# A one-layer hybrid decoder step: first-norm rows moved behind the mix, the projection split at the pool's chunks, one product moved to GpSimd and one square to ScalarE

## The chip, the cores and the metric

The kernel runs on the 8 cores of one Trainium2 chip. Each core has one prompt sequence of 2048 tokens and 16 sample sequences of 8 tokens, and all cores run the same program on their own data. The metric is the device time of one execution in microseconds (us), taken on the slowest core, and compared as the median of several executions.

## What is computed

Per token row of 1024 values (weights are shared by all rows):

```
h  = rmsnorm(x, norm1_g);  z = h @ w_in;  zx, zg, zp = split(z, 512)
xc = causal_conv4(zx);  r = sigmoid(xc @ wa + ba);  i = sigmoid(xc @ wx + bx)
a  = exp(-8 * r * softplus(-lam));  b = sqrt(1 - a*a) * (i * xc)
hl[t] = a[t] * hl[t-1] + b[t]                      (recurrence over time)
mixed = concat(hl * gelu(zg), pool(zp) @ pool_w * pool_scale)
x  = x + mixed @ w_out
u  = rmsnorm(x, norm2_g) @ ffn_up;  gate, val = split(causal_conv3(u), 3072)
x  = x + (gelu(gate) * val) @ ffn_down;  y = rmsnorm(x, final_g)
```

The states (last rows of the convolutions, of the pool and of the recurrence) are outputs too.

## The kernel before

**Tiling and stages.** The 2176 tokens of a core are 17 row tiles of 128 (rows 0 to 16 below; row 3 is the sample tile). Three stages follow each other: the mixing stage (first norm, w_in, convolution, gates, recurrence, pool, w_out, second norm), the up stage (72 steps of ffn_up with its convolution, Gelu and product) and the down stage (17 tiles of ffn_down and the last norm).

**Segments.** The mixing stage is cut in time into five segments k = 0 to 4 of 512, 448, 448, 448 and 320 tokens. `N1_OF[k]` are the rows that segment k needs after the first norm (k = 2: 8, 9, 10; k = 3: 11 to 14; k = 4: 15, 16), `O_OF[k]` the rows whose mix is complete with segment k (k = 0: 0 to 3; 1: 4 to 6; 2: 7 to 10; 3: 11 to 13; 4: 14 to 16). Channels of the recurrence lie on the partitions, in four chunks c = 0 to 3 of 128.

**Order of work.** Every engine has its program written out by hand as a loop over k; engines meet only at semaphores, and each runs its own list in order. In loop k:

- TensorE (PE): `w_in_mm` for the four zx chunks, `zp_all` (pool input and its band matrices), `gates_mm` and the four zg chunks of `w_in_mm`, then `w_out_mm(k - 1, j)`, the projection of the rows of the segment before. PSUM banks are numbered in the order of use, and a bank's next user waits for its last reader.
- VectorE (DVE): `taps(k)` (convolution), `cast(k)`, `recurrence(k - 1)` in two halves, `f1(k)`, second norm of a left row, first norm (`n1_xn`) of rows `n1[2:]`, then the adds `x1_add` and second norms `n2_xn` of the projected rows, and at the end of the loop `n1_xn` for the first two rows of `N1_OF[k + 2]`. In loop 1 the first two rows of `N1_OF[2]` (8 and 9) are normed between `cast` and `recurrence`.
- ScalarE (ACT): `conv_id`, pool evictions, `gates` (Tanh), `gz_out` (Gelu), `decay` (Exp), `n2_sq`, `root` (Sqrt), sums of squares for the norms. Exp, Sqrt and Tanh/Gelu need a table load at each change.
- GpSimd (POOL): `squares` (a*a), `rstd1` and `rstd2` (the norms' powers of 1 x 128 values), weight loads with cast.
- SyncE (SP): loads, stores of x1, and the transposes `turn_n1` and `turn_n2` that put a normed row into H, the transposed operand of the matmuls. Rows 0 to 7 are transposed on PE instead.

**recurrence(k).** For a pair of chunks: the product `f` of `ti` (gated input) and `a2` (root) by 0.5, the scan, the copy of its last column, and the mix `H = a2 * gz` in bf16, which signals `v_mix`. `w_out_mm(k, j)` waits for the mix of all four chunks (`v_mix >= 4k + 4`), then runs 8 chunks per half of the output: four of H, four of the pool (`mixP`).

**Chain of a first-norm row.** ACT square sum, POOL `rstd1`, DVE `n1_xn`, SP `turn_n1`, then PE `w_in_mm`. The normed row lies in two buffers `xn1`, so from row 10 on `n1_xn(j)` waits until the transpose of row j - 2 has landed (`h1T`):

```
if j >= N1_PE + 2:
    q.wait_ge(s["h1T%d" % (j % 2)], h1_landed(j - 2)[j % 2])
```

Lines: every ACT instruction is recorded at L979 (the helper `act`). DVE: L1217 `n1_xn`, L1223 `x1_add`, L1232 `n2_xn`, L1249 `taps`, L1278 `cast`, L1284 `f1`, L1292 the product f, L1310 scan, L1323 mix, L1375 taps of the up stage. POOL: L651 `squares`, L596/L598 norms. PE: L790 w_in, L801 gates, L827/L837 band, L874 projection, L890/L896 up, L958 down. SP: L492 `turn_n1`, L487 `turn_n2`.

## Time and profile before

| | before |
|---|---|
| median of 3 runs | 771.13 us (771.08 to 771.73) |
| the profiled execution's own time | 769.0 us |
| its span (core 7, the slowest) | 767.4 us; the others 763.2 to 766.7 |
| PE, DVE, ACT, POOL busy | 92%, 65%, 48%, 32% of the span |
| mean granted TensorE clock | 0.986 to 0.993 of full speed |

The span is the time from the first to the last instruction of the core. A busy share is an average over the three stages, which have different limits, so a change inside the mixing stage has to be read from that stage's stretches. The page also cuts the span into 40 slices of 19.2 us, with each engine's busy tenths:

```profile
PE   1888898979699899999999999999999999999995
PEld 1343343435344455555555555555554444444442
DVE  2648679786898888878887878887884042222222
ACT  4499778775754555555545555555552011111011
```

The first 13 slices are the mixing stage, slices 14 to 30 the up stage, the rest the down stage.

### The profile page before, as it was taken

How to read it: one execution, taken by the hardware profiler on the slowest of the kernel's cores; microseconds unless marked ns; L12 is line 12 of the kernel's file. 1: busy time of each engine (PE TensorE's matmuls, PEld its weight loads, DVE VectorE, ACT ScalarE, POOL GpSimd, SP SyncE). 2: the span in 40 equal slices, each digit the busy share in tenths (PEclk: the TensorE clock that was granted, in tenths of full speed). 3: DMA queues.
4: the chain of work that ended last, by engine and by line, in shares of the span. 5: the costliest groups of instructions: out<-in, count | busy, mean ns of one | idle time of the engine just before them, and what ended most of it. 6: DMA issues, size and time to landing. Idle time of an engine off the chain costs nothing.

```text
span 767.4 us, 11377 instructions; the slowest of 8 cores (763.2 to 767.4 us)
## 1 busy us (share of the span) xinstructions
PE 709.1 (92%) x3720; PEld 354.4 (46%) x3720; DVE 497.3 (65%) x733; ACT 370.9 (48%) x605; POOL 245.2 (32%) x263
## 2 busy tenths in 40 slices
PE   1888898979699899999999999999999999999995
PEld 1343343435344455555555555555554444444442
DVE  2648679786898888878887878887884042222222
ACT  4499778775754555555545555555552011111011
POOL 5053123404144345525534434433435010000000
PEclk9999899999999999999999999999999999999998
DMA  9998385919995166236144134044038653233321
GB/s 202 179 298 148 107 182 145 226 27 156 230 243 153 50 83 83 27 58 82 18 67 56 11 45 56 4 53 56 2 56 165 125 184 113 87 111 111 109 83 55
DMA packets 77161, 81.41 MB, mean 106 GB/s; under 512 B 31247, under 2 KB 61583, under 8 KB 77086
## 3 DMA queue, kind: packets, MB, share of 16 engines
q0 software_dynamic: 35472, 24.55, 25.9%
q1 hardware_dynamic: 41630, 56.13, 25.4%
q8 instruction: 30, 0.49, 0.3%
q14 instruction: 29, 0.24, 0.1%
HBM read 79.30 MB, written 19.32 MB: 129 GB/s over the span
## 4 chain that ended last, share of the span: by engine, by line
PE 68%; DVE 10%; issue 8%; ACT 5%; DMA 5%; POOL 2%; DVEq 0%; SPq 0%; ACTq 0%; POOLq 0%
PE ps L896 33%; PE ps L958 20%; PE ps L890 9%; PE ps L874 4%; ACT sb_arena L979 4%; DMA sb_H<-ffn_down 3%; DVE sb_arena L1310 3%; DMA sb_xa<-xp 1%; DVE sb_arena L1375 1%; PE ps L790 1%; DVE sb_arena L1249 1%; DVE sb_arena L1217 1%; ACT L979 1%; DVE sb_arena L1292 1%; DVE sb_arena L1232 1%
## 5 line engine op out<-in xcount | busy, mean ns | idle before, releaser
L1375 DVE SCALAR_TENSOR_TENSOR sb_arena<-ps,sb_vecs,sb_arena 128x832 f32<-128x832 f32 (+4 forms) x384 | 284.7, 773 | 63.8 <-ACT sb_arena L979 53.6
L896 PE MATMUL ps<-sb_H,sb_xa 128*128 128x418 bf16 (+1 forms) x1536 | 274.6, 339 | 2.5 <-DMA sb_H<-sb_arena 2.5
L979 ACT ACTIVATE sb_arena<-ps,sb_vecs 128x512 f32<-128x512 f32 (+3 forms) x164 | 151.1, 924 | 158.3 <-PE ps L896 134.8
L896 PEld LDWEIGHTS ps<-sb_H,sb_xa 128*128 128x128 bf16 x1536 | 150.2, 98 | 125.2 <-issue 3.3
L979 ACT ACTIVATE sb_arena<-sb_arena 128x832 f32<-128x832 f32 (+5 forms) x126 | 102.8, 831 | 191.0 <-DVE sb_arena L1431 158.2
L641 POOL TENSOR_TENSOR sb_arena<-sb_arena 128x832 bf16<-128x832 f32 (+1 forms) x72 | 125.0, 1736 | 192.2 <-ACT sb_arena L979 152.7
L596 POOL TENSOR_SCALAR sb_stats<-sb_stats 128x1 f32<-128x1 f32 x51 | 17.3, 338 | 249.3 <-ACT sb_arena L979 249.0
L890 PE MATMUL ps<-sb_H,sb_xa 128*128 128x512 bf16 x384 | 86.6, 379 | 0.0
L1431 DVE TENSOR_TENSOR sb_arena<-ps,sb_arena 128x1024 f32<-128x1024 f32 x17 | 20.8, 1224 | 93.5 <-PE ps L958 93.5
L958 PE MATMUL ps<-sb_arena 128*128 128x512 bf16 x340 | 78.9, 379 | 0.0
L958 PE MATMUL ps<-sb_H,sb_arena 128*128 128x512 bf16 x340 | 78.0, 379 | 0.8 <-DMA sb_H<-ffn_down 0.8
L790 PE MATMUL ps<-sb_H,sb_arena 128*128 128x451 bf16 (+4 forms) x320 | 63.4, 353 | 5.5 <-ACT sb_arena L979 2.5
L979 ACT ACTIVATE sb_arena<-ps 128x32 f32<-128x32 f32 (+7 forms) x160 | 51.2, 338 | 14.3 <-PE ps L813 9.6
L890 PEld LDWEIGHTS ps<-sb_H,sb_xa 128*128 128x128 bf16 x384 | 37.6, 98 | 43.7
L958 PEld LDWEIGHTS ps<-sb_H,sb_arena 128*128 128x128 bf16 x340 | 33.2, 98 | 41.1 <-issue 1.2
L958 PEld LDWEIGHTS ps<-sb_arena 128*128 128x128 bf16 x340 | 33.3, 98 | 40.1
L1434 DVE SCALAR_TENSOR_TENSOR sb_arena<-sb_arena,sb_stats,sb_xa 128x1024 f32<-128x1024 f32 x17 | 21.8, 1284 | 42.7 <-POOL sb_stats L598 42.7
L790 PEld LDWEIGHTS ps<-sb_H,sb_arena 128*128 128x128 bf16 x320 | 31.0, 99 | 35.0 <-issue 9.9
L874 PE MATMUL ps<-sb_arena,sb_H 128*128 128x512 bf16 x136 | 37.5, 401 | 8.9 <-DVE sb_H L1323 6.4
L651 POOL TENSOR_TENSOR sb_arena<-sb_arena 128x448 f32<-128x448 f32 (+2 forms) x20 | 20.0, 1023 | 63.2 <-ACT sb_arena L979 63.2
L874 PE MATMUL ps<-sb_arena 128*128 128x512 bf16 x136 | 36.9, 396 | 0.0
L958 PE MATMUL ps<-sb_xa,sb_arena 128*128 128x512 bf16 x136 | 34.9, 379 | 0.0
(79 smaller groups left out, 504.1 us busy)
## 6 DMA issues: line engine op xcount, KB each, us to landing
sb_xa<-ffn_up POOLq DMA_DIRECT2D x24, 512.0 KB, 10.9
x1s<-sb_arena SPq DMA_DIRECT2D x17, 512.0 KB, 5.0
sb_arena<-x1s SPq DMA_DIRECT2D x17, 512.0 KB, 4.1
y<-sb_arena SPq DMA_DIRECT2D x17, 512.0 KB, 2.9
sb_xa<-xp SPq DMA_DIRECT2D x16, 512.0 KB, 7.4
sb_arena<-xp SPq DMA_DIRECT2D x16, 512.0 KB, 5.0
sb_arena<-ffn_down POOLq DMA_DIRECT2D x5, 512.0 KB, 14.3
sb_arena<-w_in POOLq DMA_DIRECT2D x2, 1024.0 KB, 24.9
```

The source lines that it names most:

```text
L641: e.tensor_tensor(out=actT[:, pr, c0:c0 + L], in0=acc_u[u % NACC][:, 0, 0:L], in1=acc_u[u % NACC][:, 1, 0:L], op=ALU.mult).then_inc(s["p_g ...
L651: e.tensor_tensor(out=a2[c][:, 0:L], in0=tr[c][:, 0:L], in1=tr[c][:, 0:L], op=ALU.mult).then_inc(s["p_a2"], 1)
L790: ins = e.matmul(bk[:, 0:L + h], lhsT=w_in_bf[:, kc, m * 128:(m + 1) * 128], rhs=H[:, kc, col - h:col + L], start=(kc == 0), stop=(kc == 7))
L874: ins = e.matmul(bk[:, half * 512:half * 512 + 512], lhsT=at, rhs=w_out_bf[:, kc, half * 512:half * 512 + 512], start=(kc == 0), stop=(kc ...
L890: ins = e.matmul(bk, lhsT=wt[:, kc, :], rhs=H[:, kc, 0:512], start=(kc == 0), stop=(kc == 7))
L896: ins = e.matmul(bk[:, SLOT_AT + n0 * i:SLOT_AT + n0 * i + UP_N[i]], lhsT=wt[:, kc, :], rhs=H[:, kc, c0 + n0 * i:c0 + n0 * i + UP_N[i]], s ...
L958: ins = e.matmul(bk[:, half * 512:half * 512 + 512], lhsT=actT[:, c, j * 128:(j + 1) * 128], rhs=wd_of(c, half), start=(c == 0), stop=(c = ...
L979: return e.activation(out=out, in_=in_, func=func, **kw)
L1310: e.tensor_tensor_scan(out=a2[c][:, 0:L], data0=tr[c][:, 0:L], data1=ti[c][:, 0:L], initial=0.0 if k == 0 else oh[:, c, 0:1], op0=ALU.mult ...
L1375: e.scalar_tensor_tensor(out=o_, in0=i_, scalar=vcol(V_FCW, a * 48 + ch), in1=o_, op0=ALU.mult, op1=ALU.add).then_inc(s["v_ut"], 1)
L1431: e.tensor_tensor(out=xr[j % 3], in0=two_of(("down", j))[:, :], in1=xr[j % 3], op=ALU.add).then_inc(s["v_yadd"], 1)
L1434: e.scalar_tensor_tensor(out=yb[j % 2], in0=xr[j % 3], scalar=stat(2, j, 2), in1=gfr, op0=ALU.mult, op1=ALU.mult).then_inc(s["v_yst"], 1)
```

## The change

1. **First-norm rows.** Rows 8 and 9, and the first two rows of the two later segments (11 and 12, 15 and 16), are normed on DVE behind `recurrence(k - 1)` of loop k, instead of ahead of it (rows 8, 9) or at the end of loop k - 1, ahead of `taps(k)` (rows 11, 12, 15, 16).
2. **Projection.** `w_out_mm` first runs the four pool chunks of both halves, which do not depend on the mix, and then for each of the four H chunks waits for that chunk's mix alone.
3. **Product f.** From segment 1 on, `ti * a2` is computed by GpSimd (`forcing`) and DVE's recurrence starts with the scan. The factor 0.5 goes into the root: sqrt(0.25 - 0.25 a*a), with a bias column `quarter`. In segment 0 DVE keeps the product, as a plain product. In GpSimd's list `forcing(k)` stands between the `rstd2` of the first and of the second projected row.
4. **Square.** From segment 2 on (`SQ_POOL = 2`) `a*a` is a Square of ScalarE behind `decay(k)`; segments 0 and 1 keep it on GpSimd.

```diff
+SQ_POOL = 2
...
+                e.memset(quarter[:, :], 0.25).then_inc(s["p_half"], 1)
...
+                def forcing(k):
+                    L = seg_len(k)
+                    for c in range(4):
+                        q.wait_ge(s["v_f1"], 4 * k + c + 1)
+                        q.wait_ge(s["a_sqrt"], 4 * k + c + 1)
+                        e.tensor_tensor(out=ti[c][:, 0:L], in0=ti[c][:, 0:L], in1=a2[c][:, 0:L], op=ALU.mult).then_inc(s["p_f"], 1)
...
-                    squares(k)
-                    for j in (o[:-1] if k < NSEG - 1 else o):
+                    if k < SQ_POOL:
+                        squares(k)
+                    for j in (o[:-1] if k < NSEG - 1 else o)[:1]:
+                        rstd2(j)
+                    if k > 0:
+                        forcing(k)
+                    for j in (o[:-1] if k < NSEG - 1 else o)[1:]:
                         rstd2(j)
...
-                    q.wait_ge(s["v_mix"], 4 * k + 4)
                     for half in range(2):
-                        for kc in range(8):
-                            at = H[:, kc, col:col + 128] if kc < 4 else mixP[:, kc - 4, col:col + 128]
-                            ins = e.matmul(bk[:, half * 512:half * 512 + 512], lhsT=at, rhs=w_out_bf[:, kc, half * 512:half * 512 + 512],
-                                           start=(kc == 0), stop=(kc == 7))
+                        r = slice(half * 512, half * 512 + 512)
+                        for kc in range(4, 8):
+                            e.matmul(bk[:, r], lhsT=mixP[:, kc - 4, col:col + 128], rhs=w_out_bf[:, kc, r], start=(kc == 4), stop=False)
+                    for kc in range(4):
+                        q.wait_ge(s["v_mix"], 4 * k + kc + 1)
+                        for half in range(2):
+                            r = slice(half * 512, half * 512 + 512)
+                            ins = e.matmul(bk[:, r], lhsT=H[:, kc, col:col + 128], rhs=w_out_bf[:, kc, r], start=False, stop=(kc == 3))
...
+                def squares(k):
+                    L = seg_len(k)
+                    for c in range(4):
+                        q.wait_ge(s["a_exp"], 4 * k + c + 1)
+                        q.wait_ge(s["v_mix"], 4 * (k - 1) + c + 1)
+                        q.wait_ge(s["v_oh"], 4 * (k - 1) + c + 1)
+                        act(a2[c][:, 0:L], tr[c][:, 0:L], AF.Square).then_inc(s["a_a2"], 1)
...
-                        act(a2[c][:, 0:L], a2[c][:, 0:L], AF.Sqrt, scale=-1.0, bias=1.0).then_inc(s["a_sqrt"], 1)
+                        act(a2[c][:, 0:L], a2[c][:, 0:L], AF.Sqrt, scale=-0.25, bias=quarter[:, 0:1]).then_inc(s["a_sqrt"], 1)
...
                     decay(k)
+                    if k >= SQ_POOL:
+                        squares(k)
                     n2_sq(o[0])
...
                     for c in c2:
-                        q.wait_ge(s["v_f"], 4 * k + c + 1)
+                        if k == 0:
+                            q.wait_ge(s["v_f"], c + 1)
+                        else:
+                            q.wait_ge(s["p_f"], 4 * (k - 1) + c + 1)
...
-                    if k == 1:
-                        n1_xn(n1[0])
-                        n1_xn(n1[1])
...
                         recurrence(k - 1, (0, 1))
                         recurrence(k - 1, (2, 3))
+                        for j in n1[:2]:
+                            n1_xn(j)
                         f1(k)
...
-                    if 0 < k and k + 2 < NSEG:
-                        for j in N1_OF[k + 2][:2]:
-                            n1_xn(j)
```

How this moves instructions is shown at two places. The first is DVE, from the last add of loop 1 to the first-norm rows of loop 2. The line numbers of the two files differ: L1217/L1250 is `n1_xn`, L1223/L1256 `x1_add`, L1249/L1282 `taps`, L1278/L1311 `cast`, L1292 the product f, L1310/L1346 the scan, L1323/L1359 the mix, L1284/L1317 `f1`. Before:

```order
L1223 TENSOR_TENSOR sb_arena<-ps,sb_arena 128x1024
L1217 SCALAR_TENSOR_TENSOR sb_arena<-sb_xa,sb_stats,sb_arena 128x1024 x2
L1249 SCALAR_TENSOR_TENSOR sb_arena<-ps,sb_vecs,sb_arena 128x448 x12
L1278 CAST sb_arena<-sb_arena 128x448 x4
L1292 SCALAR_TENSOR_TENSOR sb_arena<-sb_arena 128x448 x2
L1310 SCALAR_TENSOR_TENSOR sb_arena<-sb_arena 128x448
```

And in the change, the same place up to `f1(2)`:

```order
L1256 TENSOR_TENSOR sb_arena<-ps,sb_arena 128x1024
L1282 SCALAR_TENSOR_TENSOR sb_arena<-ps,sb_vecs,sb_arena 128x448 x12
L1311 CAST sb_arena<-sb_arena 128x448 x4
L1346 SCALAR_TENSOR_TENSOR sb_arena<-sb_arena 128x448
L1351 COPY sb_arena<-sb_arena 128x1
...
L1346 SCALAR_TENSOR_TENSOR sb_arena<-sb_arena 128x448
L1351 COPY sb_arena<-sb_arena 128x1
L1359 TENSOR_TENSOR sb_H<-sb_arena 128x448 x2
L1250 SCALAR_TENSOR_TENSOR sb_arena<-sb_xa,sb_stats,sb_arena 128x1024 x2
L1317 SCALAR_TENSOR_TENSOR sb_arena<-sb_arena 128x448 x4
```

The two rows have moved from ahead of the taps to between the last mix and `f1`, and the products ahead of the scans are gone.

The second place is GpSimd in loop 2, around the square of the decay (L596/L599 and L598/L601 are one norm; L651 `squares`, L662 `forcing`, L686/L702 the copy of two history columns). Before:

```order
L596 TENSOR_SCALAR sb_stats<-sb_stats 128x1
L598 TENSOR_TENSOR sb_stats<-sb_stats,sb_mhalf 128x1
L651 TENSOR_TENSOR sb_arena<-sb_arena 128x448 x4
L596 TENSOR_SCALAR sb_stats<-sb_stats 128x1
L598 TENSOR_TENSOR sb_stats<-sb_stats,sb_mhalf 128x1
L596 TENSOR_SCALAR sb_stats<-sb_stats 128x1
L598 TENSOR_TENSOR sb_stats<-sb_stats,sb_mhalf 128x1
L686 COPY sb_H<-sb_H 128x8x2
```

And in the change:

```order
L599 TENSOR_SCALAR sb_stats<-sb_stats 128x1
L601 TENSOR_TENSOR sb_stats<-sb_stats,sb_mhalf 128x1
L662 TENSOR_TENSOR sb_arena<-sb_arena 128x448 x4
L599 TENSOR_SCALAR sb_stats<-sb_stats 128x1
L601 TENSOR_TENSOR sb_stats<-sb_stats,sb_mhalf 128x1
L702 COPY sb_H<-sb_H 128x8x2
```

Four wide instructions stand there as before, but one norm later: behind row 4's, ahead of row 5's.

## Rows read from the trace of the kernel before

**Rows 1.** Windows: length; busy us (count) of PE, PEld, DVE, ACT, POOL; granted clock; DMA.

```profile
88.00:106.00 18.00, 18.00 (x73) 7.69 (x72) 7.66 (x7) 12.28 (x20) 6.86 (x11) 0.85 0.56 150
141.00:186.00 45.00, 40.15 (x216) 19.58 (x215) 33.37 (x47) 30.81 (x53) 13.40 (x21) 0.96 0.51 121
215.00:256.00 41.00, 38.21 (x195) 18.73 (x194) 36.91 (x62) 19.47 (x32) 19.91 (x18) 1.00 0.65 184
256.00:768.00 512.00, 502.39 (x2591) 253.22 (x2589) 310.39 (x427) 199.72 (x323) 157.74 (x136) 0.99 0.37 72
```

**Rows 2.** PE's waits, 50 to 256 us: total us, times, longest.

```profile
PE ps L874 <- DVE sb_H L1323: 6.4, 3, 2.8
PE ps L801 <- ACT sb_arena L979: 3.5, 4, 1.5
PE ps L896 <- DMA sb_H<-sb_arena: 2.5, 1, 2.5
PE ps L874 <- ACT sb_arena L979: 2.2, 1, 2.2
PE ps L801 <- DVE sb_arena L1278: 1.8, 2, 1.3
PE ps L827 <- DVE sb_arena L1249: 1.6, 1, 1.6
```

**Rows 3.** Timeline of PE: start, us, instruction, idle before it.

```profile
128.90 1.02 PE L874 MATMUL ps<-sb_arena,sb_H 128*128 128x512 bf16 x4 [1.62 <-DVE sb_H L1323]
...
140.39 6.29 PE L790 MATMUL ps<-sb_H,sb_arena 128*128 128x451 bf16 x32 [0.98 <-DMA sb_H<-sb_arena]
...
183.57 4.59 PE L790 MATMUL ps<-sb_H,sb_arena 128*128 128x323 bf16 x32
```

**Rows 4.** Chain of waits: the projections of loops 1 and 3.

```profile
87.77 16.73 PE ps L874 x64
...
168.07 15.66 PE ps L874 x64
```

**Rows 5.** Timeline of DVE and ACT in loop 1.

```profile
69.31 2.48 DVE L1217 SCALAR_TENSOR_TENSOR sb_arena<-sb_xa,sb_stats,sb_arena 128x1024 bf16<-128x1024 f32 x2
```

```profile
74.81 1.28 ACT L979 ACT_TABLE_LOAD   x1 [1.10 <-DVE sb_arena L1310]
...
81.59 1.16 ACT L979 ACTIVATE sb_arena<-ps,sb_der 128x448 f32<-128x448 f32 x2 [0.58 <-DVE sb_arena L1310]
...
83.66 1.16 ACT L979 ACTIVATE sb_arena<-ps,sb_der 128x448 f32<-128x448 f32 x2 [0.92 <-DVE sb_arena L1310]
```

**Rows 6.** Timeline of DVE in loop 2.

```profile
118.67 1.15 DVE L1292 SCALAR_TENSOR_TENSOR sb_arena<-sb_arena 128x448 f32<-128x448 f32 x2
119.74 1.15 DVE L1310 TENSOR_TENSOR_SCAN sb_arena<-sb_arena 128x448 f32<-128x448 f32 x1
```

**Rows 7.** Transposes from 104 us on, us from issue to landing: `turn_n1`, then `turn_n2`.

```profile
DMA to landing us min/median/max: 3.9/4.7/5.9
```

```profile
DMA to landing us min/median/max: 3.0/4.5/12.9
```

**Rows 8.** Timeline of DVE: the first row of segment 4, at the end of loop 2.

```profile
146.11 1.28 DVE L1217 SCALAR_TENSOR_TENSOR sb_arena<-sb_xa,sb_stats,sb_arena 128x1024 bf16<-128x1024 f32 x1 [0.97 <-POOL sb_stats L598]
```

**Rows 9.** Wide products on GpSimd: alone, and beside DVE's row norms (timeline).

```profile
89.85 3.60 POOL L651 TENSOR_TENSOR sb_arena<-sb_arena 128x448 f32<-128x448 f32 x4 [14.39 <-ACT sb_arena L979]
...
131.84 5.67 POOL L651 TENSOR_TENSOR sb_arena<-sb_arena 128x448 f32<-128x448 f32 x4 [8.80 <-ACT sb_arena L979]
```

```profile
132.00 3.83 DVE L1217 SCALAR_TENSOR_TENSOR sb_arena<-sb_xa,sb_stats,sb_arena 128x1024 bf16<-128x1024 f32 x2
```

**Rows 10.** ScalarE: its waits for the adds (timeline), and a pass over 448 columns.

```profile
137.12 1.06 ACT L979 ACTIVATE sb_arena<-sb_arena 128x1024 bf16<-128x1024 f32 x1 [3.58 <-DVE sb_arena L1223]
...
209.49 1.06 ACT L979 ACTIVATE sb_arena<-sb_arena 128x1024 bf16<-128x1024 f32 x1 [1.10 <-DVE sb_arena L1223]
```

```profile
L979 ACT ACTIVATE sb_arena<-sb_arena 128x448 f32<-128x448 f32 x12 | 5.9, 564 | 0.0
```

23 lines of the change are left out of this document (14 added, 9 removed).

## The prediction

> **What bounds the kernel now.** I read the windows of busy time first. From 256 us on, PE is busy 502.39 of 512 us [rows 1], and the change touches nothing there: whatever moves the start of that stretch moves the end by as much. So the question is when PE gets through the mixing stage. Before 256 us PE has holes; the list of its waits [rows 2] names them: 6.4 us in three waits for the mix (the longest 2.8, in loop 4), 3.5 for ScalarE's Tanh ahead of gate matmuls, 2.2 for ScalarE ahead of the first projection, 1.8 for the cast, 1.6 for the last taps, 2.5 for the last second-norm row ahead of the up stage. Most of these come from one chain: DVE, busy 33.37 of 45 us and 36.91 of 41 [rows 1], runs taps, cast, product, scan and mix in a row, and Tanh waits for scans, Gelu and the projection for mixes. A second cost hides in the clock: the projection of loop 3 takes 15.66 us for 64 matmuls and that of loop 1 takes 16.73 [rows 4], where 48 of them in loop 2 fit in 128.90 to 139.41 [rows 3], 0.219 us each, 14.0 for 64. The granted clock is 0.85 and 0.96 of full speed (2.4 GHz, the lower level is 1.2) in these stretches [rows 1]: each time PE had waited just before (2.2, and 6.4 less 1.62 and 2.8, 2.0 us [rows 2, 3]), it began at the lower level. That is 2.7 and 1.7 us.
>
> **The change part by part**, as the time at which PE reaches each place.
>
> *Loop 1.* Rows 8 and 9 leave the front of recurrence(0): 2.4 us of DVE (2.48 less the overlap of two neighbours) [rows 5]. ScalarE waited three times for scans of this recurrence, 1.10, 0.58 and 0.92 us, 2.60 together [rows 5]. With every scan 2.4 earlier, 2.4 of that goes; ScalarE is full otherwise, and the fold that the projection waits for ends 2.4 earlier. The projection's clock loss I keep: its wait for the fold (2.2) [rows 2] stays. Rows 8 to 10 are needed by loop 2 only some 17 us later, so their transposes (4.7, at most 5.9) [rows 7] are hidden by the projection. **-2.4.** In segment 0 the product stays on DVE: zero.
>
> *Loop 2.* DVE loses rows 11 and 12 ahead of the taps, 2.4 again, but its first taps then follow w_in chunk by chunk, 1.6 us apart (6.29 for four) [rows 3], and so far ahead DVE only waits for the last chunk: I count 0.6 of it. It loses four products, two of which hold the scan back by 1.07 (118.67 to 119.74) [rows 6], so 2.14 for four. The mix, at 128.9 before [rows 3], ends at 128.9 - 2.4 - 0.6 - 2.1 = 123.8, and PE's wait there is gone; PE could be done with the projection 4.7 us earlier. But a new chain takes over. Rows 11 and 12 are normed only now, until 126.3; row 14 needs row 12's buffer, so it waits for that transpose: issued about 127.2, landed 4.7 later [rows 7] at 131.9; normed at 133.2, and its own transpose lands 4.4 later at 137.6, where w_in of loop 3 began at 140.39 before [rows 3]. Row 14, not the mix, decides. What waits behind row 13 and 14 on DVE is x1_add of row 4 (until 134), and behind it ScalarE's sum and root; on SP, loads of rows 15 and 16 wait behind the two transposes, not needed before 139. **-2.8 in total at this point.** Bounds: with both transposes at 3.9 the start is 136.2, with 5.9 it is 140.0, so -4.2 to -0.4.
>
> *Loop 3.* Between 140.39 and 183.57 [rows 3] PE waited 1.3 for the cast, 1.0 for Tanh and 2.0 for the mix (parts of [rows 2]) and lost 1.7 to the clock. DVE used to norm rows 15 and 16 first, from 146.11 on, 1.28 each, with 0.97 of waiting ahead of the first [rows 8]: 3.5 at least, and with 2.14 of products and the 2.8 from before, 8.4 leave the path. The mix, before which PE began at 168.07 [rows 4], ends near 160 and PE gets to the projection at 161: no wait, and I take the clock loss as gone with it. **-6.0, in total -8.8.** The transposes of rows 15 and 16 have the whole projection as cover.
>
> *Loop 4.* The wait for the last taps (1.6) stays, and 0.4 of the Tanh wait (1.5). The mix comes 2.14 sooner, and the first tile's pool chunks, 8 x 0.219 = 1.75 us, run while PE still waits, so of 2.8 [rows 2] nothing is left: 1.1 + 2.8. This is the one place where the split of the projection pays; elsewhere its wait is already gone. **-3.9, in total -12.7** at the start of the up stage.
>
> *Tail.* From there DVE is the bound (36.91 of 41), through the second half of recurrence(4), the first up taps and the last rows' norms. DVE is 8.8 + 2.14 = 10.9 early after mix 3, and its own four narrow products save 1.6 more. Against that: four Squares on ScalarE, 0.56 for 448 columns and some 0.45 for 320, 1.8 together, where ScalarE waited 1.10 for the add [rows 10], cost 0.7; the hop to GpSimd adds one narrow product (0.7) between root and scan, half hidden by the second norm. The scan's start moves about 11.3. Then contention. Four wide products take 3.60 on GpSimd alone, and 5.67 beside DVE's row norms, which take 3.83 instead of 2.47 [rows 9]: 1.36 for DVE. In loops 2 and 3 the new products fall where DVE is waiting for the projection; here they run beside the scans, and I charge 1.0 (0 to 1.4, by these rows). **-11.0.** The Trainium skill (GPSIMD Engine Reference, Key points) says that GpSimd shares its SBUF interfaces with VectorE and contends with VectorE instructions that have two SBUF inputs; scan, mix and row norm are such, the taps (PSUM and SBUF) are not. By that rule each forcing beside them would be paid, not only the last; [rows 9] agree with it.
>
> *Squares to ScalarE in loops 2 and 3:* four passes of 0.56 behind Exp, where ScalarE waited 3.58 us for the projection's first add in loop 2 [rows 10], which covers them; zero, and GpSimd no longer disturbs rows 13 and 14. Were that cover gone, 2.3 us per segment would stand ahead of the root. The norm of the second projected row stands behind forcing, about 1.5 us late; it delays one n2_xn, and the taps of loop 3 by at most that, inside PE's slack there.
>
> The sum for the profiled execution is 769.0 - 11.0 = 758.0; it lay 2.1 under the median of 771.1, which gives **760.1 us**.
>
> **Rivals.**
> 1. *Transposes bind harder* (15%): each about 5.9 instead of 4.5, loop 3 starts at 140.0 and 2.4 of the gain is gone, and the up stage's first step waits for row 10's turn: some -8, 763. For: row 14 had PE waiting already (0.98) [rows 3]. Against: GpSimd's loads are not yet running.
> 2. *Contention everywhere* (12%): the four products of GpSimd run beside DVE's norms and scans in loops 1 to 3 as well, 1.36 of DVE each time [rows 9]: -11 + 3 x 1.36 = -7, 764. Against: DVE waits for the projection's tiles there. (It is what the rule quoted from the Trainium skill's GPSIMD Engine Reference, Key points, would do here.)
> 3. *More of the clock comes back* (11%): fewer holes in loop 1 let the first projection start at full speed: -11 - 2.7, near 757.
> 4. *Slower* (7%): the queue of first-norm rows. Two landings stand in series between mix 1 and w_in of loop 3. The change breaks even when its start comes 11 us later than 137.6, that is 5.5 more for each landing, from about 10 us on. One of 12.9 is on record [rows 7], beside weight loads. With two such: 137.6 + 16.7 = 154.3, 14 later than before, and 771.1 - 11 + 17 = 777.
> 5. *No change* (5%): the waits move and nothing is won; 771. The chain above would have to be broken at every loop; the weight of DVE's removed work, 2.4 + 3 x 2.14 + 1.6 us of products and rows, speaks against it.
>
> **How the numbers follow.** The forecast has 50%. A measurement of this kernel can tell about 0.2%, 1.5 us. Faster by more: 50 + 15 + 12 + 11 = 88%; within: 5%; slower: 7%. The range takes in the bounds of row 14 (-4.2 to -0.4 instead of -2.8), of the contention, the clock's return (757) and rivals 1 and 2 with 2 us around: 755.5 to 766.5.
>
> **What would show it.** Right: PE waits for the mix fall from 6.4 to under 1; the projection of loop 3 takes about 14.0; DVE's scans follow the casts with no wait for GpSimd; PE's wait for a DMA of a normed row ahead of w_in of loop 3 grows from 1.0 to 2 or 3; the up stage runs solid from about 244 instead of 255.6. Wrong: waits of DVE's scans on GpSimd; PE waiting over 5 us for a transpose; a projection newly at the lower clock; up starts later than 250.

## The result, and the profile after

The changed kernel takes 767.02 us (median of 6 runs) against 771.33 us of the kernel before beside it; the ratio is 0.9951 (0.9934 to 0.9969), 3.8 us less by the ratio. It is faster, but by about a third of the forecast 11 us, and 767.02 lies above the range of 755.5 to 766.5. One run of each kernel (890 and 797 us) was in the chip's slower state; the medians count these runs, the ratio leaves them out. The profiled execution took 766.71 us, its span 765.1 us on core 3.

These are the waits of PE from 50 to 260 us in the kernel after (total us, times, longest; three dots mark left-out lines here and below):

```profile
PE ps L806 <- DMA sb_H<-sb_arena: 4.9, 1, 4.9
PE ps L843 <- ACT sb_arena L998: 3.9, 6, 1.1
PE ps L843 <- DVE sb_arena L1282: 3.4, 1, 3.4
...
PE ps L889 <- ACT sb_arena L998: 2.0, 1, 2.0
PE ps L915 <- DMA sb_H<-sb_arena: 1.9, 1, 1.9
PE ps L915 <- DVE sb_arena L1427: 1.9, 1, 1.9
...
PE ps L817 <- ACT sb_arena L998: 1.2, 2, 0.8
```

Against [rows 2]: the 6.4 us for the mix are gone, and no wait for L1359 is left. The wait for a transposed first-norm row ahead of w_in of loop 3 has grown from 0.98 [rows 3] to 4.9, the wait for the last taps from 1.6 to 3.4. Ahead of the up stage (L915) stand a wait of 1.9 for a second-norm transpose and, at 254.25 us, one of 1.9 for the up taps. The line numbers for PE in the new file are L806 w_in, L817 gates, L843 band, L889/L894 projection, L915 up.

The timeline of PE in the same execution (start, us, instruction, idle before it and what ended it):

```profile
92.58 1.89 PE L889 MATMUL ps<-sb_arena 128*128 128x512 bf16 x8 [1.96 <-ACT sb_arena L998]
...
106.39 0.93 PE L806 MATMUL ps<-sb_H,sb_arena 128*128 128x451 bf16 x4
...
137.27 1.89 PE L894 MATMUL ps<-sb_arena,sb_H 128*128 128x512 bf16 x8
144.02 7.97 PE L806 MATMUL ps<-sb_H,sb_arena 128*128 128x451 bf16 x32 [4.86 <-DMA sb_H<-sb_arena]
...
182.13 4.59 PE L806 MATMUL ps<-sb_H,sb_arena 128*128 128x323 bf16 x32
...
194.71 0.22 PE L843 MATMUL ps<-sb_arena 128*128 128x128 bf16 x1 [3.36 <-DVE sb_arena L1282]
...
195.57 4.01 PE L806 MATMUL ps<-sb_H,sb_arena 128*128 128x320 bf16 x16
...
199.96 2.34 PE L806 MATMUL ps<-sb_H,sb_arena 128*128 128x320 bf16 x16
...
214.58 9.68 PE L915 MATMUL ps<-sb_H,sb_xa 128*128 128x418 bf16 x54 [1.92 <-DMA sb_H<-sb_arena]
```

The first projection now takes 13.8 us from its start to that of w_in (92.58 to 106.39); before it took 16.6, counted the same way (the 16.73 of [rows 4] run to the end of its last matmul). On average over the 8 cores its own length fell from 15.8 to 14.0 us. But the clock is lost elsewhere. The 32 matmuls of w_in of loop 3, right behind the wait of 4.86 us, take 7.97 us instead of 6.29 [rows 3], and the 16 of 128x320 behind the wait of 3.36 us take 4.01, the next 16 of the same shape 2.34. The windows of that execution give the granted clock (columns as in [rows 1]):

```profile
144.00:148.00 4.00, 3.98 (x13) 1.66 (x14) 0.73 (x1) 3.02 (x5) 3.68 (x6) 0.57 0.84 150
...
168.00:182.00 14.00, 14.00 (x67) 6.39 (x66) 10.04 (x11) 12.90 (x22) 4.55 (x5) 1.00 0.76 143
195.00:199.00 4.00, 4.00 (x23) 2.38 (x20) 3.69 (x8) 3.05 (x5) 0.00 (x0) 0.57 1.33 304
```

It is 0.57 of 2.4 GHz right behind both waits, so most of these 4 us ran at 1.2 GHz. It is 1.00 through the projection of loop 3, which before had begun at the lower level.

To see where time was won, I cut each core's timeline at the starts of w_in of loops 1 to 4 and of the up stage. This table holds means over the 8 cores, in us:

| stretch | predicted | before | after | difference |
|---|---|---|---|---|
| w_in of loop 1 to 2 | -2.4 | 48.2 | 44.2 | -4.0 |
| loop 2 to 3 | -0.4 | 35.8 | 37.6 | +1.8 |
| loop 3 to 4 | -6.0 | 42.4 | 38.1 | -4.3 |
| loop 4 to up | -3.9 | 31.7 | 32.7 | +1.0 |
| up to the end | +1.7 | 551.4 | 551.1 | -0.3 |
| sum | -11.0 | | | -5.8 |

The mean span fell by 4.0 (765.2 to 761.2), less than 5.8, since row 7's norm, which ends the untouched beginning, started at 52.2 us on average before and at 54.0 after. Core 3 stands out with 58.8: PE waited 5.42 us at 35.99 for the w_in weights. In the versions e1 to e12 the mean lay between 51.9 and 53.9, with single late cores in some of them (59.1 in e11), and it was 53.1 in a second profile of the changed kernel (e16).

How the transposes of rows 13 and 14 (L494), which w_in of loop 3 waits for, are issued shows in the timeline of SP's queue, kernel after:

```profile
129.44 3.40 SPq L494 DMA_TRANSPOSE sb_H<-sb_arena  x2
132.90 1.02 SPq L474 DMA_DIRECT2D sb_xa<-xp  x2
134.03 1.23 SPq L489 DMA_TRANSPOSE sb_H<-sb_arena  x1
135.77 0.34 SPq L480 DMA_DIRECT2D sb_arena<-xp  x1
136.21 5.51 SPq L494 DMA_TRANSPOSE sb_H<-sb_arena  x2
```

Ahead of them stand the transposes of rows 11 and 12, the loads of rows 15 and 16 (512 KB each), a second-norm transpose and the residual load of row 6. An issue is the time that SP's queue is held by one transfer before it can take the next. For a transpose it is 1.2 us when nothing is pending (e3 below); here the pair takes 5.51. The second of the two, row 14's, is this one in the change; the same transpose of the kernel before and of e3 follows, each issued less than 0.6 us behind the norm:

```profile
139.06 2.66 SPq L494 DMA_TRANSPOSE sb_H<-sb_arena  x1
```

```profile
136.29 1.71 SPq L492 DMA_TRANSPOSE sb_H<-sb_arena  x1
```

```profile
133.53 1.24 SPq L494 DMA_TRANSPOSE sb_H<-sb_arena  x1
```

Row 14's norm ended at 136.84 in the change, so its transpose was issued 2.2 us later; from the issue it landed in 4.7 us, and w_in started 0.2 behind that.

These are timelines of the same execution, first DVE and then GpSimd:

```profile
134.36 2.48 DVE L1250 SCALAR_TENSOR_TENSOR sb_arena<-sb_xa,sb_stats,sb_arena 128x1024 bf16<-128x1024 f32 x2 [0.46 <-DMA sb_H<-sb_arena]
...
180.32 1.22 DVE L1256 TENSOR_TENSOR sb_arena<-ps,sb_arena 128x1024 f32<-128x1024 f32 x1 [1.35 <-DMA sb_arena<-xp]
184.44 1.28 DVE L1265 SCALAR_TENSOR_TENSOR sb_arena<-sb_arena,sb_stats 128x1024 bf16<-128x1024 f32 x1 [2.90 <-POOL sb_stats L601]
186.33 1.28 DVE L1265 SCALAR_TENSOR_TENSOR sb_arena<-sb_arena,sb_stats 128x1024 bf16<-128x1024 f32 x1 [0.60 <-POOL sb_stats L601]
187.74 1.22 DVE L1256 TENSOR_TENSOR sb_arena<-ps,sb_arena 128x1024 f32<-128x1024 f32 x1
188.88 5.58 DVE L1282 SCALAR_TENSOR_TENSOR sb_arena<-ps,sb_vecs,sb_arena 128x320 f32<-128x320 f32 x12
```

```profile
141.39 4.69 POOL L662 TENSOR_TENSOR sb_arena<-sb_arena 128x448 f32<-128x448 f32 x4 [1.05 <-ACT sb_arena L998]
...
178.24 5.02 POOL L662 TENSOR_TENSOR sb_arena<-sb_arena 128x448 f32<-128x448 f32 x4 [0.73 <-ACT sb_arena L998]
```

Rows 13 and 14 are normed by 136.8, in time; it is the landing that is late (144.0). In loop 4 the taps (L1282, at 188.88) start 6.75 us behind w_in (182.13), and before them DVE waits 1.35 us for the residual of row 9 and 2.90 and 0.60 for powers that stand on GpSimd behind the four products.

### The profile page after: what moved, and what is told of

Same layout as the page of the kernel before. It is cut to its first block, busy times and chain, and to the rows that moved or that the text cites. A ratio compares the mean times of both kernels' runs of the same rounds, so it can differ in the third digit from the quotient of the medians.

```text
span 765.1 us, 11382 instructions; the slowest of 8 cores (757.2 to 765.1 us)
## 1 busy us (share of the span) xinstructions
PE 709.0 (93%) x3720; PEld 355.7 (46%) x3720; DVE 489.9 (64%) x717; ACT 377.4 (49%) x617; POOL 253.6 (33%) x268
## 4 chain that ended last, share of the span: by engine, by line
PE 74%; DMA 6%; ACT 6%; issue 5%; DVE 5%; POOL 2%; SPq 1%; DVEq 0%; ACTq 0%; POOLq 0%
PE ps L915 35%; PE ps L977 23%; PE ps L909 10%; ACT sb_arena L998 5%; DMA sb_arena<-w_in 3%; PE ps L829 2%; PE ps L806 2%; DMA sb_H<-sb_arena 2%; DVE sb_arena L1346 1%; ACT L998 1%; DVE sb_arena L1407 1%; POOL sb_arena L662 1%; SPq L494 1%; POOL sb_stats L601 1%; DMA sb_vecs<-vecs 1%
## 5 line engine op out<-in xcount | busy, mean ns | idle before, releaser
L915 PE MATMUL ps<-sb_H,sb_xa 128*128 128x418 bf16 (+1 forms) x1536 | 274.6, 339 | 3.8 <-DMA sb_H<-sb_arena 1.9
L915 PEld LDWEIGHTS ps<-sb_H,sb_xa 128*128 128x128 bf16 x1536 | 150.1, 98 | 126.5 <-issue 4.6
L998 ACT ACTIVATE sb_arena<-sb_arena 128x832 f32<-128x832 f32 (+5 forms) x118 | 98.8, 847 | 182.7 <-DVE sb_arena L1463 157.2
L599 POOL TENSOR_SCALAR sb_stats<-sb_stats 128x1 f32<-128x1 f32 x51 | 15.3, 300 | 283.3 <-ACT sb_arena L998 282.2
L977 PE MATMUL ps<-sb_arena 128*128 128x512 bf16 x340 | 78.9, 379 | 0.0
L806 PE MATMUL ps<-sb_H,sb_arena 128*128 128x451 bf16 (+4 forms) x320 | 66.8, 367 | 8.0 <-DMA sb_H<-sb_arena 4.9
L998 ACT ACTIVATE sb_arena<-ps 128x32 f32<-128x32 f32 (+7 forms) x160 | 51.4, 341 | 21.8 <-PE ps L829 15.8
L909 PEld LDWEIGHTS ps<-sb_H,sb_xa 128*128 128x128 bf16 x384 | 37.6, 98 | 43.6
L806 PEld LDWEIGHTS ps<-sb_H,sb_arena 128*128 128x128 bf16 x320 | 32.4, 102 | 39.3 <-issue 13.6
L1466 DVE SCALAR_TENSOR_TENSOR sb_arena<-sb_arena,sb_stats,sb_xa 128x1024 f32<-128x1024 f32 x17 | 21.8, 1284 | 42.4 <-POOL sb_stats L601 42.4
L829 PE MATMUL ps<-sb_arena,sb_H 128*128 128x512 bf16 x136 | 34.2, 405 | 5.4 <-DMA sb_arena<-w_in 5.4
L601 POOL TENSOR_TENSOR sb_stats<-sb_stats,sb_mhalf 128x1 f32<-128x1 f32 x51 | 32.7, 642 | 7.6
L1282 DVE SCALAR_TENSOR_TENSOR sb_arena<-ps,sb_vecs,sb_arena 128x448 f32<-128x448 f32 (+1 forms) x48 | 27.7, 643 | 10.1 <-ACT sb_arena L998 10.1
```

Source lines behind the costliest of these rows:

```text
L601: e.tensor_tensor(out=stat(kind, j, 2), in0=stat(kind, j, 1), in1=mhalf[:, :], op=ALU.pow).then_inc(s[name], 1)
L806: ins = e.matmul(bk[:, 0:L + h], lhsT=w_in_bf[:, kc, m * 128:(m + 1) * 128], rhs=H[:, kc, col - h:col + L], start=(kc == 0), stop=(kc == 7))
L829: ins = e.matmul(bk, lhsT=H[:, kc, col:col + 128], rhs=w_in_bf[:, kc, 1024:1536], start=(kc == 0), stop=(kc == 7))
L909: ins = e.matmul(bk, lhsT=wt[:, kc, :], rhs=H[:, kc, 0:512], start=(kc == 0), stop=(kc == 7))
L915: ins = e.matmul(bk[:, SLOT_AT + n0 * i:SLOT_AT + n0 * i + UP_N[i]], lhsT=wt[:, kc, :], rhs=H[:, kc, c0 + n0 * i:c0 + n0 * i + UP_N[i]], s ...
L977: ins = e.matmul(bk[:, half * 512:half * 512 + 512], lhsT=actT[:, c, j * 128:(j + 1) * 128], rhs=wd_of(c, half), start=(c == 0), stop=(c = ...
```

## The experiments

Differences are against the changed kernel unless said otherwise. Three quantities decide most of them. They are worked out from each core's timeline in every version, as means over 8 cores: when row 14's norm ends, counted from the start of w_in of loop 2; how long after that norm w_in of loop 3 starts ("landing": the wait for SP's queue, the transfer and 0.2 us more); and how far the taps of loop 4 start behind w_in of loop 4.

| version | ratio to before (95%) | loop 1 to 2 | 2 to 3 | 3 to 4 | 4 to up | row 14 normed | landing | taps 4 |
|---|---|---|---|---|---|---|---|---|
| before | 1 | 48.2 | 35.8 | 42.4 | 31.7 | 31.3 | 4.5 | 3.9 |
| changed | 0.9951 (0.9934-0.9969) | 44.2 | 37.6 | 38.1 | 32.7 | 30.5 | 7.1 | 6.6 |
| e1 without part 1 | 0.9994 (0.9982-1.0006) | 47.9 | 36.1 | 40.7 | 32.5 | 30.2 | 5.9 | 6.6 |
| e9 part 1 alone | 1.0027 (0.9994-1.0059) | 44.9 | 41.5 | 39.7 | 35.4 | 35.3 | 6.2 | 7.3 |
| e10 without part 2 | 0.9972 (0.9949-0.9994) | 45.1 | 40.0 | 38.4 | 33.2 | 31.4 | 8.6 | 6.5 |
| e8 without part 3 | 0.9993 (0.9978-1.0008) | 44.3 | 40.5 | 38.4 | 33.1 | 33.0 | 7.5 | 7.2 |
| e11 without part 4 | 0.9955 (0.9932-0.9977) | 44.3 | 39.0 | 38.3 | 34.2 | 33.0 | 6.0 | 7.0 |
| e2 powers first | 0.9964 (0.9945-0.9982) | 44.4 | 38.3 | 38.4 | 34.3 | 30.9 | 7.4 | 6.0 |
| e3 turns first | 0.9928 (0.9902-0.9955) | 44.2 | 34.6 | 39.9 | 32.6 | 30.9 | 3.7 | 7.0 |
| e4 both | 0.9949 (0.9916-0.9982) | 44.1 | 34.3 | 39.9 | 34.8 | 30.6 | 3.7 | 6.4 |
| e5 loads last | 0.992 (0.9903-0.9937) | 44.3 | 36.4 | 37.8 | 32.5 | 30.5 | 5.9 | 6.6 |
| e12 residual first | 0.9926 (0.9902-0.995) | 44.1 | 35.6 | 38.9 | 33.0 | 30.8 | 4.8 | 6.7 |
| e6 up weights early | 1.0022 (1.0006-1.0037) | 44.6 | 38.6 | 38.7 | 37.1 | 30.7 | 7.9 | 13.2 |
| e7 = e5 + e6 | 1.001 (0.9993-1.0026) | 44.8 | 36.9 | 38.0 | 37.6 | 30.4 | 6.5 | 13.6 |
| e13 one weight late | 1.0001 (0.9984-1.0018) | 44.3 | 38.6 | 38.5 | 35.8 | 30.2 | 8.4 | 6.8 |
| e14 = e5 + e13 | 0.997 (0.9956-0.9984) | 44.1 | 36.5 | 38.0 | 35.0 | 30.5 | 6.0 | 6.7 |
| e15 = e14, powers first in loop 3 | 0.9971 (0.9951-0.9991) | 44.8 | 36.6 | 38.1 | 34.8 | 30.5 | 6.1 | 6.0 |
| e16 changed, again | 0.9938 (0.9915-0.9961) | 44.1 | 38.0 | 38.3 | 32.1 | 30.7 | 7.3 | 6.7 |
| e17 = e5, again | 0.9917 (0.9891-0.9943) | 44.6 | 36.4 | 38.0 | 33.0 | 30.3 | 6.2 | 6.6 |

How far a stretch scatters can be read from versions whose program is the same there. Loop 2 to 3 is untouched in e6, e13 and e16 and took 38.6, 38.6 and 38.0 us beside the change's 37.6, with landings of 7.9, 8.4 and 7.3 beside 7.1. So a difference of 1 us in that stretch, and of 1.3 in the landing, can be scatter as long as SP's list is the change's. With the list of e5 the stretch lay between 36.4 and 36.9 in five versions, with that of e3 at 34.6 and 34.3.

**Is it the rows, the transposes or the powers? e1 to e4.** e1 undoes part 1:

```diff
+                    if k == 1:
+                        n1_xn(n1[0])
+                        n1_xn(n1[1])
...
-                        for j in n1[:2]:
-                            n1_xn(j)
...
+                    if 0 < k and k + 2 < NSEG:
+                        for j in N1_OF[k + 2][:2]:
+                            n1_xn(j)
```

> The change with part 1 undone (all six first-norm rows where they were before), parts 2 to 4 kept. Read in stretches between the starts of the w_in matmuls, means of the 8 cores: 1 to 2 is 48.2 us before and 44.2 with the change, 2 to 3 is 35.8 and 37.6, 3 to 4 is 42.4 and 38.1, 4 to the up stage 31.7 and 32.6. Theory A (row 14's transpose, which waits for rows 11 and 12, is what costs loop 2): 1 to 2 goes back to about 46 to 48, 2 to 3 falls to about 33.5 with PE's wait for a transpose under 1 us instead of 4.9, 3 to 4 about 40. Total about the change's own, 766 to 768. Rival B (the product on GpSimd is what costs): 2 to 3 stays at 36 or more, total 769 or more.

e2 puts all second-norm powers of loops 1 to 3 ahead of the products on GpSimd:

```diff
-                    for j in (o[:-1] if k < NSEG - 1 else o)[:1]:
+                    n = 1 if k == NSEG - 1 else 4
+                    for j in (o[:-1] if k < NSEG - 1 else o)[:n]:
                         rstd2(j)
```

> The change, but in loops 1 to 3 GpSimd does the norms of all projected rows before the products f, instead of after the first norm; loop 4 unchanged. Theory A (second norms stand 3 to 4 us behind the products, which delays the taps of loops 3 and 4): DVE's waits of 2.9 and 3.8 us for these norms fall under 1.5, the wait of PE for the last taps in loop 4 falls from 3.4 to about 1.5, 4 to up falls from 32.6 to 30.5 or so, the clock does not fall there; total 763 to 765. Rival B (loop 4 is held by row 10's load or the turn of row 10, not by the norms): 4 to up moves by under 0.5, total 766 to 768.

e3 lets SP, in loop 2, issue all four first-norm transposes first; the loads of rows 15 and 16, the left second-norm transpose and the residual load of row 6 come behind:

```diff
-                    for j in ahead[:2]:
-                        load_xa(j)
-                    for j in left:
+                    if k != 2:
+                        for j in ahead[:2]:
+                            load_xa(j)
+                    for j in left if k != 2 else ():
...
+                    if k == 2:
+                        for j in ahead[:2]:
+                            load_xa(j)
+                        for j in left:
+                            turn_n2(j)
+                            load_xb(j + 3)
```

> The change, but in loop 2 SyncE issues the transposes of rows 13 and 14 directly behind those of rows 11 and 12, and the loads of rows 15 and 16, the turn of row 3 and the load of row 6 after them. Theory A (the two transposes take 7 us instead of 4.4 because 1.5 MB of loads and one more transpose are issued just ahead): PE's wait ahead of w_in of loop 3 falls from 4.9 to 2 to 3, stretch 2 to 3 from 37.6 to 35.5, and the granted clock does not fall there; total 764 to 766. Rival B (the series of two landings alone is the cost): stretch 2 to 3 stays over 37. Either may pay for it when the load of row 6 comes later.

e4 is both.

> The two edits of e2 and e3 together. If both losses are separate, the stretches add: 2 to 3 about 35.5, 4 to up about 30.5, total 761 to 763. If loop 4's loss is only the clock's answer to the hole at w_in of loop 3, e4 is no better than e3.

Without part 1 almost nothing is left of the gain: 0.9994. By the numbers of its expectation e1 came out as the rival said (36.1 us for loop 2 to 3, 769.6 us in all) and not as theory A; but this does not make the product on GpSimd the cost, since without that product (e8 below, 0.9993) the gain is lost as well. PE's waits of e1 say what comes back:

```profile
PE ps L817 <- DVE sb_arena L1311: 4.9, 2, 2.6
PE ps L915 <- DMA sb_H<-sb_arena: 4.1, 1, 4.1
```

The 4.9 us are for the casts, which stand behind the two norms. With the transposes first (e3), the landing falls from 7.1 to 3.7 us and loop 2 gains 3.0. Split at the issue, as means over the cores, row 14's transpose was issued 0.2 us behind the norm and landed 3.2 later in e3; 2.2 and 4.7 in the change; 0.3 and 4.0 before. The same row of PE's timeline in e3 also shows the clock:

```profile
137.13 6.29 PE L813 MATMUL ps<-sb_H,sb_arena 128*128 128x451 bf16 x32 [0.85 <-DMA sb_H<-sb_arena]
```

After a wait of 0.85 us the 32 matmuls take 6.29 us; after 4.86 they took 7.97. So SP's order in loop 2 cost 3.0 us in that stretch, as the table says, and the clock 1.7 us more, which count in the next one. Loop 3 is 1.8 us longer in e3 all the same, where PE waits 2.6 us for ScalarE at 149.5, and in the whole time e3's interval overlaps the change's. Powers first (e2) wins nothing: what DVE no longer waits for GpSimd comes back ahead of the up stage, where the wait for row 10's transpose is 4.1 on the slowest core (4.3 on average, 2.1 in the change). Together (e4) they are no better than e3.

**Each part alone: e8 to e11.** e8 takes the product back to VectorE in every segment, with the root of the change:

```diff
-                    if k > 0:
-                        forcing(k)
...
-                    if k == 0:
+                    if True:
...
-                            q.wait_ge(s["a_sqrt"], c + 1)
-                            q.wait_ge(s["v_f1"], c + 1)
+                            q.wait_ge(s["a_sqrt"], 4 * k + c + 1)
+                            q.wait_ge(s["v_f1"], 4 * k + c + 1)
```

> Against the changed kernel the product stays on VectorE in every segment; the rows behind the mix, the split projection and the Squares on ScalarE stay. Theory A (part 1 carries the gain): VectorE gets 2.1 us of products back per segment ahead of the scans and loses the contention with GpSimd; waits of VectorE for the rstd behind the product (2.9 to 3.8 us) go; time within 1 us of the changed kernel's 767.0. Theory of the prediction (2.14 us of product per segment are on the path in loops 2 to 4): 771 to 774, with the mix waits of PE back.

e9 is the kernel before with part 1 alone:

```diff
-                    if k == 1:
-                        n1_xn(n1[0])
-                        n1_xn(n1[1])
...
+                        for j in n1[:2]:
+                            n1_xn(j)
...
-                    if 0 < k and k + 2 < NSEG:
-                        for j in N1_OF[k + 2][:2]:
-                            n1_xn(j)
```

> The kernel before with part 1 alone (rows 8 and 9 behind recurrence(0), rows 11, 12, 15, 16 behind the mix of their loop). If part 1 carries the gain by itself (first form of theory A): 767 to 768. If each part only works with the other, since the rows now stand behind the scans and so behind VectorE's products, as the run with the product on VectorE suggests (770.6): loop 1 falls by 4 us, loop 2 (w_in of loop 2 to w_in of loop 3) grows by 4 to 5, and the time is the kernel before's, 770 to 772.

e10 gives `w_out_mm` its old wait and loop:

```diff
+                    q.wait_ge(s["v_mix"], 4 * k + 4)
                     for half in range(2):
...
+                        for kc in range(8):
+                            at = H[:, kc, col:col + 128] if kc < 4 else mixP[:, kc - 4, col:col + 128]
```

> Against the changed kernel only part 2 is undone: the projection waits for all four mixes and runs its chunks in the old order. The mix now ends well ahead of the projection in loops 1 to 3, so nothing is lost there; the prediction gave the split 1.75 us, in loop 4 alone. The prediction: 768.5 to 769, with a wait for the mix of 1 to 2 us ahead of the projection of loop 4. Rival (the mix of loop 4 too is early, since PE is held by the last taps and the pool's evictions there): 767.0 as the changed kernel, within 0.7.

e11 is one line:

```diff
-SQ_POOL = 2
+SQ_POOL = 5
```

> Against the changed kernel only part 4 is undone: a*a is computed on GpSimd in every segment. Four squares take about 3.7 us on GpSimd ahead of the root and of the product, where ScalarE took 1.96 behind Exp. The prediction: 2.3 us per segment stand ahead of the root where ScalarE's cover is gone; with its wait for the first add (2.0 to 3.6 us) covering most of it, 0.5 to 1.5 us in each of three segments, 768.5 to 771. Rival (root and product are not on the path before loop 4): 767 to 768, loop 4 alone longer by 1 us.

The parts are worth 3.8 us together, but part 1 alone is at 1.0027, and parts 2 to 4 without it at 0.9994. The sum of the two would be slightly slower than before. The table shows where. Part 1 frees DVE ahead of the recurrence (loop 1 to 2: 44.9 against 48.2), but it puts rows 11 to 14 behind it, so whatever DVE does before the mix now delays row 14. In e9 row 14 is normed at 35.3 instead of 30.5, and loop 2 to 3 takes 41.5. With the product on VectorE (e8) it is normed at 33.0, 2.5 us late (four products take 2.14 by [rows 6]), and w_in of loop 3 starts 2.9 later; loops 3 and 4 differ by only 0.3 and 0.4, and the up stage to the end by 2.1 (553.2 against 551.1). At 0.9993 e8 comes close to what the prediction's own theory expected of it, but PE's waits for the mix did not come back; the loss came by way of row 14. Squares on GpSimd (e9, e11) delay row 14 by contention: DVE and GpSimd slow each other down. This is DVE's timeline of e9, and GpSimd's of e11, where four squares took 5.67 before [rows 9]:

```profile
139.28 3.82 DVE L1217 SCALAR_TENSOR_TENSOR sb_arena<-sb_xa,sb_stats,sb_arena 128x1024 bf16<-128x1024 f32 x2
```

```profile
133.52 6.93 POOL L654 TENSOR_TENSOR sb_arena<-sb_arena 128x448 f32<-128x448 f32 x4 [7.44 <-ACT sb_arena L998]
```

In e9 and e11 the norms of rows 13 and 14 take 3.82 us together on every core, as before the change; without squares beside them they take 2.48. In e11 row 14 is normed 2.5 later than in the change, though its landing is 1.1 shorter, so loop 2 to 3 loses 1.4, little more than the scatter. Over the whole kernel e11 cannot be told from the change. Undoing the projection's split (e10) costs 0.9 in loop 1 and 2.4 in loop 2. Row 14 is normed 0.9 later and its landing takes 8.6 us instead of 7.1; PE waits 7.36 us for it on the slowest core. The added landing lies in SP's queue: row 13's transpose holds it for 3.7 us instead of 2.3, so row 14's is issued 3.7 behind its norm instead of 2.2, and lands in 4.7 as in the change. The scatter named above covers it (8.4 in e13), and in the whole time the intervals of e10 and the change overlap, so e10 does not size the split.

**Which transfer is in the way: e5, e12, e17.** e5 moves only the loads of rows 15 and 16 behind the transposes of rows 13 and 14:

```diff
-                    for j in ahead[:2]:
+                    for j in ahead[:2] if k != 2 else ():
...
-                    for j in ahead[2:]:
+                    for j in ahead[2:] if k != 2 else ahead:
```

> Only this against the changed kernel: in loop 2 SyncE issues the loads of rows 15 and 16 behind the transposes of rows 13 and 14 instead of ahead of them; nothing is given up elsewhere. Theory A (the row of transposes of rows 13 and 14 stands behind 3.4 us of load issue and those loads' transfers): the wait of PE ahead of w_in of loop 3 (4.9 us) falls to 1 to 2 us, the stretch from w_in of loop 2 to w_in of loop 3 from 37.6 to about 34.5 us, and, since the loads of rows 15 and 16 are not needed before loop 4's w_in, 763 to 764 us. Theory C (DMA transfers of the residual rows, weights and turns are the wall from loop 3 on): the stretch falls to 34.5 as well, but the next ones grow by 1.5 to 3 us, and the time stays within 1 us of the changed kernel's 767.0.

e12 also moves the left second-norm transpose behind them, but leaves the residual load of row 6 in front:

```diff
                     for j in left:
-                        turn_n2(j)
+                        if k != 2:
+                            turn_n2(j)
                         load_xb(j + 3)
                     for j in n1[2:]:
                         turn_n1(j)
+                    if k == 2:
+                        for j in left:
+                            turn_n2(j)
```

> Against the changed kernel SyncE's list in loop 2 is: load of row 6's residual, transposes of rows 13 and 14, then the left second-norm transpose and the loads of rows 15 and 16. Of the two versions with an early turn, the one with every other transfer behind took 3.0 us from loop 2 and gave 1.8 back in loop 3, where row 6's residual load came late. If that load is the cause: 2 to 3 at 34.6 us, 3 to 4 at 38.1 or less, time 762 to 763.5. If the left second-norm transpose that now comes late is the cause (its buffer holds the next second norm back): 3 to 4 stays at 39 to 40 and the time at 764 to 765.

The landing is 5.9 us without the two loads, 4.8 without the second-norm transpose too, 3.7 with nothing in front (e3). A residual load ahead costs 1.1 us, a transpose 1.1, the two row loads together 1.2, by differences of one step each. Both halves of the landing grow with what stands ahead: the issue comes 0.2, 0.7, 1.4 and 2.2 us behind the norm in e3, e12, e5 and the change, and the transfer takes 3.2, 3.9, 4.3 and 4.7. Loop 3 stays at 37.8 only where row 6's residual and the second-norm transpose keep their places (e5); it is 38.9 with the transpose alone behind, 39.9 with both. So the two causes named ahead of e12 each hold a part of it. e5 measured lower than the change (0.992), and both were run again side by side:

> The changed kernel itself, on the same chip as the next run, so that the two can be compared directly: ratio 0.995 to the kernel before, as measured.

> The changed kernel with the loads of rows 15 and 16 behind the transposes of rows 13 and 14, again. If it is the better version: 1 to 2 us below the changed kernel of this call (its stretch from w_in of loop 2 to w_in of loop 3 is 1.2 us shorter, row 7's norm to the end 1.7). If the lower time of the first measurement was the start of one core: within 0.7.

The changed kernel came to 766.64 us, the version with late loads to 764.12. Loop 2 to 3 is 36.4 against 38.0, from row 7's norm to the end 706.6 against 708.3. The 1.7 us in the profiles and 2.5 in the medians agree with the first measurement (1.7 and 2.3). The gain in loop 2 to 3 is seen both times; that the whole kernel is faster is likely and not proven, since the intervals overlap both times.

**Loop 4 and the up weights: e6, e7, e13 to e15.** e6 issues the first two up weights in loop 3, ahead of the products, instead of at the start of loop 4; e7 adds e5's edit:

```diff
-                    if k == NSEG - 1:
-                        q.wait_ge(s["v_n1xn"], NTILES)
...
-                        load_up(0)
-                        load_up(1)
...
+                    if k == NSEG - 2:
+                        q.wait_ge(s["v_n1xn"], NTILES)
...
+                        load_up(0)
+                        load_up(1)
                     if k > 0:
                         forcing(k)
```

> Only this against the changed kernel: GpSimd issues the first two up weight loads in loop 3, some 8 us earlier. Theory C: the first up step waits for row 10's transpose, which queues behind those weights (1.9 us, 4 to 5 in the versions with the rows earlier); with the weights gone earlier the wait is under 0.5 and the stretch from w_in of loop 4 to the up stage falls from 32.7 to about 31, total -1.5 to -2, unless the weights now delay the first-norm turns of rows 15 and 16, which would show as a wait of PE for DMA ahead of w_in of loop 4. Rival (the last up wait is for VectorE, DMA is only the last of several): time as the changed kernel, 767.0, within 0.5.

> Both edits, the later loads of rows 15 and 16 and the earlier up weights. If DMA order alone is what held the change below its forecast, the two gains add: -3 and -1.5 to -2, 762 to 763 us. If the segments' critical path is DVE and GpSimd from loop 3 on (theory B, products on GpSimd 4.7 to 5.1 us per four instead of the 3.6 assumed, and the second-norm powers behind them), only the first waits go and the gain comes back as waits for casts, taps and Gelu: 765 to 767.

e6 is the worst version but one (1.0022), e7 is at 1.001; neither of the outcomes named ahead of e6 and e7 came. PE's longest waits in e6 are these:

```profile
PE ps L843 <- ACT sb_arena L998: 13.7, 7, 8.8
```

ScalarE stood 9.7 us behind a residual add of DVE, and DVE had waited 5.1 us for powers, which GpSimd computes behind the weight issues and the products, and 6.1 for a second-norm transpose, as DVE's timeline shows:

```profile
184.00 1.28 DVE L1265 SCALAR_TENSOR_TENSOR sb_arena<-sb_arena,sb_stats 128x1024 bf16<-128x1024 f32 x1 [5.06 <-POOL sb_stats L601]
191.35 1.28 DVE L1265 SCALAR_TENSOR_TENSOR sb_arena<-sb_arena,sb_stats 128x1024 bf16<-128x1024 f32 x1 [6.07 <-DMA sb_H<-sb_arena]
```

These are the issues from 174 to 200 us on core 4, first of the changed kernel, then of e6 (KB each, median us to landing):

```profile
sb_xa<-ffn_up POOLq DMA_DIRECT2D x4, 512.0 KB, 18.4
sb_arena<-xp SPq DMA_DIRECT2D x3, 512.0 KB, 6.7
...
sb_H<-sb_arena SPq DMA_TRANSPOSE x3, 6.6
```

```profile
sb_xa<-ffn_up POOLq DMA_DIRECT2D x4, 512.0 KB, 19.4
sb_arena<-xp SPq DMA_DIRECT2D x2, 512.0 KB, 9.6
...
sb_H<-sb_arena SPq DMA_TRANSPOSE x3, 13.7
```

The median of three second-norm transposes there is 13.7 us to landing instead of 6.6. The taps of loop 4 start 13.2 us behind w_in. Only the wait for row 10 ahead of the up stage is gone, as the theory wanted. e13 tries the other direction and holds the second weight until the mix of segment 3, in loop 4:

```diff
-                        load_up(1)
...
+                    if k == NSEG - 1:
+                        q.wait_ge(s["v_mix"], 4 * NSEG - 4)
+                        load_up(1)
```

e14 is e13 with e5's edit; e15 is e14 with the powers of rows 8 and 9 ahead of the products in loop 3:

> Against the changed kernel only the second up weight load (two of four issues on GpSimd) is held until the last mix of loop 4, some 16 us later; up steps need it some 24 us after the up stage starts. If those weight packets are what makes the second-norm turns and residual loads of loop 4 slow (turns 6.6 us there, 13.7 when the weights started in loop 3, 4.0 in loop 2): the turn of row 10 lands 2 us sooner, the wait of the first up step for a DMA (0.8 to 4) is gone, w_in of loop 4 to the up stage 31 to 31.5 instead of 32.7, total -1 to -2: 765 to 766 (median of the changed kernel 767.0). If loop 4 is bound by VectorE and by the products on GpSimd alone: no change, 767.

> The later loads of rows 15 and 16 (764.7 by themselves) and the later second weight load. Weight theory: 763 to 763.5, 4 to up at 31 to 31.5. VectorE theory: 764.7.

> As the one before it, and in loop 3 the powers of rows 8 and 9 stand ahead of the four products on GpSimd. VectorE waited 2.9 and 0.6 us for them behind the products (4.7 to 5.1 us, where 3.6 was assumed). If that queue is what starts the taps of loop 4 late (6.5 us behind w_in there, 4.2 before) once the DMA is relieved: taps 2 us earlier, the wait of PE for the last taps falls from 3.4 to 1.6 or less, low-clock time behind it is gone, 4 to up 29.5 to 30.5 and 761 to 762. If the residual of row 10 (spill of row 7, 7.4 us to landing, then the load) starts the taps late: no change in the wait for the taps, time within 0.7 of the run before it.

e13 fails too (1.0001). The wait for row 10's transpose ahead of the up stage is 5.1 us on average (2.1 in the change); the weight now passes while that transpose is pending. This is SP's queue of e13, core 4, and PE behind it:

```profile
210.12 10.30 SPq L489 DMA_TRANSPOSE sb_H<-sb_arena  x1
```

```profile
219.21 11.05 PE L917 MATMUL ps<-sb_H,sb_xa 128*128 128x418 bf16 x49 [8.94 <-DMA sb_H<-sb_arena]
```

e14 (0.997) and e15 (0.9971) miss their expectations as well; the late weight costs what e5 had won. In e15 the taps of loop 4 start 6.0 us behind w_in, in e14 6.7: the powers' place behind the products accounts for some 0.7 us, where 2 were expected. DVE's waits in the 14 us before w_in of loop 4 and up to the taps are, as means over the cores, 4.6 us for PE, 1.4 for GpSimd and 0.5 for residuals before; 1.2, 4.6 and 1.3 in the change; 1.1, 1.9 and 2.1 in e15 (and 0.5 for a transpose); with the product on VectorE (e8) 0.3, 2.8 and 2.4. Take one away and the next one holds the adds. No part of the change brings this about alone: with any one of them undone the taps still start 6.5 to 7.2 us behind w_in, with part 1 by itself 7.3.

## Why the prediction was wrong

The five terms missed by -1.6, +2.2, +1.7, +4.9 and -2.0 us, 5.2 together (11.0 forecast, 5.8 measured in the stretches). Two steps failed: in loop 2 the landing of row 14's transpose, whose cause the runs show, and in loop 4 the start of the taps and the wait for row 10's transpose, the larger miss, whose cause stays open in part.

**Loop 1 (-2.4, measured -4.0).** The mechanism held, and the size was off on the clock. On the two slowest cores PE's waits shrink by 2.0 us (2.19 to 1.10 for Gelu's side, and the 0.92 ahead of a fold gone), as forecast. The clock loss of the first projection, which I kept since its wait for the fold stays (it does, 2.0), is gone: the projection takes 13.97 us on every core, 2.8 less than on the slowest core before and 1.9 less on average. This is the rival "more of the clock comes back", which had 11%. That the wait's length does not decide it was to be seen before: with the same wait of 2.21 us on all 8 cores the projection took 13.97 us on core 3 and 15.5 to 16.9 on the others.

**Loop 2 (-0.4, measured +1.8): the first step that failed.** The chain I named, row 12, row 14, transposes, w_in of loop 3, was the right one. Row 14's norm ended 30.5 us after w_in of loop 2, where the working gave 31.1 (133.2, less 104.5 of [rows 4] moved forward by 2.4). The term that missed was the landing of row 14's transpose, 4.4 us where 7.1 were measured. I counted 4.4 from the end of the norm, near the medians of [rows 7] (4.7 and 4.5), which run from the issue. From the issue it was 4.7 in the change too; what I put at nothing was the wait of 2.2 us for SP's queue ahead of it. The working spoke of the loads of rows 15 and 16 only as waiting behind transposes. In SP's list they also stand ahead of those of rows 13 and 14, with a second-norm transpose and a residual load. e3 gives more than the whole difference back by reordering that list (3.7), e5 the 1.2 that the two loads cost. It was the rival "transposes bind harder" (15%), but with another mechanism: each was to take 5.9 from its issue. The four products, charged at 2.1 us, are worth 2.5 for row 14 by e8.

**Loop 3 (-6.0, measured -4.3).** The waits for casts and mix went as forecast, and the projection runs at the upper level throughout (168.31 to 182.13, 13.8 us). What is missing is 1.7 us, the size of the longer w_in at its head: 7.97 us on average instead of 6.29, behind the longer wait of loop 2. The forecast was read on core 7, where the projection of this loop had lost 1.7 us to the clock; the mean over the cores was 0.8, so the agreement to a tenth is partly luck.

**Loop 4 (-3.9, measured +1.0): the second step that failed.** As means over the cores the stretch splits into three. The mix did come early and nothing waits for it: from the taps to the projection's start it takes 13.5 us instead of 17.1, and this -3.5 is close to the forecast. But the taps start 6.6 us behind w_in instead of 3.9, +2.7: I let the wait for the last taps stay at 1.6, and it is 3.4. PE now reaches w_in of loop 4 before DVE has finished the rows of the loop before; DVE's wait for PE became waits for GpSimd's powers and for residual transfers. And from the projection to the up stage 1.8 us are lost, since the wait for row 10's transpose rose from 0.3 to 2.1; of this the sum had nothing, though rival 1 named it. The products on GpSimd took 4.7 to 5.0 us for four of 448 columns and 4.8 for 320, where the prediction charged 3.60 and some 2.8 from a square of one tensor. Their being 1.1 to 2 us longer, with the powers of rows 8 and 9 behind them, was called "inside PE's slack". e15 sizes the place of those powers in loop 3 at 0.7 us of the taps; the cause of the rest of the 2.7 stays open.

**Tail (+1.7, measured -0.3 from up on).** The sum itself does not close: a scan that moves by 11.3 us, less 1.0 for contention, gives -10.3 and not -11.0, and by it the forecast would have been 760.8. The contention is there, but not as a loss after the up stage's start: the first two narrow scans, beside GpSimd's products, took 1.33 and 1.06 us where the last two took 0.87 and 0.88, and the first one waited 0.89 us for GpSimd on seven of the eight cores. That wait was one of the named signs of being wrong; it did not move the end. Here VectorE's relief pays: e8 is 2.1 us longer from there on. The Trainium skill (GPSIMD Engine Reference, Key points) says that GpSimd and VectorE share SBUF interfaces and contend with VectorE instructions that have two SBUF inputs. The runs agree where squares stood beside norms (3.82 us for two norms against 2.48), and there the change removes it, which I had costed at nothing (part 4). e11 shows 1.4 us in loop 2 and 1.5 in loop 4, near the scatter, and its ratio cannot be told from the change's.

**Part 2, the split.** I gave it 1.75 us in loop 4 alone and nothing elsewhere. e10 finds 0.9 in loop 1, 2.4 in loop 2, 0.3 and 0.5 after, and 0.9972 against 0.9951 with overlapping intervals. Of the 2.4, 1.5 are landing, which scatters by nearly as much, so the split's worth is not settled.

**The start.** The rest of the difference, 5.8 in the stretches against 3.8 to 4.3 in the times, lies before row 7's norm, on the core that started latest. It varies from version to version and in the same kernel run again (53.1 and 54.0), so I read it as scatter; a cause was not looked for.

**What stays open.** Why the issue of row 13's transpose holds SP's queue for 2.3 us in the change and for 3.4 to 3.7 in e10 and e13, when SP's order is the same. Which of residual, power and transpose bounds loop 4 once all are relieved together: no run relieved all of them, as the three residual buffers were left as they are.

## What to carry to other kernels

When an operand's producer is moved later to free an engine, follow the operand to its landing, not to its end: write down what the issuing queue's list holds between the last transfer and this one, and add what each of them costs (0.6 to 1.1 us for a half-megabyte load or a transpose here). A figure "from issue to landing" leaves out the wait for the issue, which was 2.2 us here and most of the miss of that term. Parts that pass the same engine do not add; moving rows behind a recurrence paid here only with the recurrence made shorter: part 1 alone and parts 2 to 4 without it gave nothing. Before counting a PE wait as won, ask which wait is next, since the matmuls behind a wait of some microseconds can run at the lower clock, which is paid on top.

## What the runs showed of the hardware that was not expected

- Two of the transposes of 128x1024 issue in 2.57 us (rows 15 and 16 of the change) when nothing is pending, and in 3.4 to 7.7 us when transfers are (rows 11 and 12 of the change, 13 and 14 of e10). Whatever stands behind them in the queue is issued later by that.
- Where GpSimd's queue sent four 512 KB weight pieces earlier (e6), the three transposes issued between 174 and 200 us landed after 13.7 us in the median instead of 6.6; the pieces took 19.4 us instead of 18.4, so it was mostly the transposes that gave way.
- GpSimd's product of two tensors (L662) took 1.14 us in the median, 0.85 to 1.82, and hardly less for 320 columns (4.76 us for four) than for 448 (4.7 to 5.0). The square of one tensor took 0.90 alone [rows 9]. How much of the difference is the second tensor and how much DVE beside it is not separated.
- After waits of 4.86 and 3.36 us PE's next matmuls took 1.7 us longer each time: 7.97 us for 32 where 6.29 is usual, 4.01 for 16 where 2.34 is. After 0.85 us (e3) there was no loss, nor was there behind 1.96 us ahead of the first projection, where the kernel before had lost 2.7 behind 2.21 on core 7 and nothing behind 2.21 on core 3. So a wait's length alone does not say whether the clock falls.
